# Linear attention stage: three loads issued later, orders of three engines changed

### What is the reference?

```python
SEQ, D_MODEL, DEPTH, GLA_HEADS, GLA_DK, GLA_DV = 2048, 1024, 2, 4, 64, 128
xn = rmsnorm(h, pre_mix_g[i])
gq, gk, gv, gg, glr, dq, dk, dv = split(xn @ w_in[i])     # 256,256,512,512,16,512,512,512
log_a = log_sigmoid(glr @ w_gla_a2[i] + b_gla_a[i]) / 16
o_gla = gla_branch(gq, gk, gv, log_a)                     # state = exp(b_last)*state + k_g^T v
o_gla = rmsnorm(o_gla, gla_norm_g[i]) * silu(gg)
...                                                       # o_dil: softmax attention of dq, dk, dv
h = h + rmsnorm(concatenate([o_gla, o_dil]) @ w_out[i], post_mix_g[i])
```

### What does the change do?

The loads of `wq0` and `wk0` move from `gla_first` into GpSimd's loop over the chunks, at n = 3; the bias table moves there too, at n = 5; the reload of `wbB` moves from n = 10 to n = 11. The orders of TensorE, ScalarE and VectorE in `gla` are permuted, and `_gla_order` with them. No instruction is added or taken away.

```diff
@@ def _gla_order():
-             ("gq", 0), ("gv", 0), ("gv", 1), ("gk", 0), ("gq", 1), ("gk", 1), ("gx", 3),
+             ("gq", 0), ("gv", 0), ("gv", 1), ("gq", 1), ("gk", 0), ("gx", 3), ("gk", 1),
...
-             ("gq", 2, 3), ("oT", 4, 0), ("gv", 4, 4), ("gg", 4, 3), ("gk", 2, 3), ("oT", 4, 1), ("gx", 2, 4),
+             ("gq", 2, 3), ("gv", 4, 4), ("oT", 4, 0), ("gg", 4, 3), ("gk", 2, 3), ("oT", 4, 1), ("gx", 2, 4),
...
-    last = [("fq", 0), ("gv", 14), ("gg", 13), ("fk", 0), ("fq", 1), ("oT", 11), ("gv", 15),
-             ("gg", 14), ("oT", 12), ("gg", 15), ("fk", 1), ("fq", 2), ("fk", 2), ("oT", 13),
+    last = [("fq", 0), ("gv", 14), ("fk", 0), ("gg", 13), ("oT", 11), ("fq", 1), ("gg", 14),
+             ("gv", 15), ("oT", 12), ("gg", 15), ("fk", 1), ("fq", 2), ("oT", 13), ("fk", 2),
@@ TensorE, gla
+            queries(1)
             keys(0)
-            queries(1)
+            decay(3)
             keys(1)
-            decay(3)
...
             for grp in range(3):
+                scores(4 * grp + 1)
                 values(4 * grp + 2)
-                scores(4 * grp + 1)
...
-                states(4 * grp + 2)
                 if grp > 0:
                     output_turned(l, 4 * grp - 1)
+                states(4 * grp + 2)
...
                 queries(2 * grp + 3)
-                output_turned(l, 4 * grp)
                 values(4 * grp + 4)
                 scores(4 * grp + 2)
                 states(4 * grp + 3)
+                output_turned(l, 4 * grp)
...
                 outputs(4 * grp + 2)
+                scores(4 * grp + 3)
                 output_turned(l, 4 * grp + 1)
-                scores(4 * grp + 3)
...
                 keys_turned(2 * grp + 2)
+                keys_turned(2 * grp + 3)
                 scores(4 * grp + 4)
-                keys_turned(2 * grp + 3)
                 gate(4 * grp + 4)
+                output_turned(l, 4 * grp + 2)
                 outputs(4 * grp + 3)
                 states(4 * grp + 4)
-                output_turned(l, 4 * grp + 2)
...
@@ ScalarE, gla
             for grp in range(3):
+                state(4 * grp + 1)
                 gate(4 * grp + 1)
+                decays(2 * grp + 3)
+                state(4 * grp + 2)
                 squares(4 * grp)
-                state(4 * grp + 1)
-                decays(2 * grp + 3)
                 root(4 * grp)
...
@@ VectorE, gla
             cumulated(0)
+            cumulated(1)
             queries(0)
-            cumulated(1)
             values(0)
+            cumulated(2)
+            values(1)
             keys(0)
-            values(1)
             queries(1)
-            cumulated(2)
             keys(1)
+            cumulated(3)
...
@@ GpSimd, gla_first
             dma(out=gnb[:, :, :], in_=gn_d[l:l + 1, :].partition_broadcast(128)).then_inc(d_gn, 16)
-            dma(out=wq0[:, :, :], in_=cols(w_in_d[l], 1552, 128)).then_inc(d_wf, 16)
-            dma(out=wk0[:, :, :], in_=cols(w_in_d[l], 2064, 128)).then_inc(d_wf, 16)
@@ GpSimd, the layer
                 nc.gpsimd.wait_ge(d_hs, 256 * l)
-            dma(out=biasM[:, :, :, :, :], in_=bias_d.rearrange("p (k r a q) -> p k r a q", k=5, r=4, a=2)).then_inc(d_bias, 16)
...
             for n in range(16):
                 if n + 1 < 16:
                     normed_gate(n + 1)
-                if n == 10:
+                if n == 3:
+                    dma(out=wq0[:, :, :], in_=cols(w_in_d[l], 1552, 128)).then_inc(d_wf, 16)
+                    dma(out=wk0[:, :, :], in_=cols(w_in_d[l], 2064, 128)).then_inc(d_wf, 16)
+                elif n == 5:
+                    dma(out=biasM[:, :, :, :, :], in_=bias_d.rearrange("p (k r a q) -> p k r a q", k=5, r=4, a=2)).then_inc(d_bias, 16)
+                elif n == 11:
                     nc.gpsimd.wait_ge(p_gk, (l + 1) * 8)
                     dma(out=wbB[:, :, :], in_=cols(w_in_d[l], 2064, 512)).then_inc(d_wB, 16)
```

More of the change, by code:

```diff
@@ L579, in gla @@
                 keys_turned(2 * grp + 2)
+                keys_turned(2 * grp + 3)
                 scores(4 * grp + 4)
-                keys_turned(2 * grp + 3)
                 gate(4 * grp + 4)
+                output_turned(l, 4 * grp + 2)
                 outputs(4 * grp + 3)
                 states(4 * grp + 4)
-                output_turned(l, 4 * grp + 2)
                 if grp < 2:
                     decay(2 * grp + 5)
+            first_queries(0)
             scores(13)
-            first_queries(0)
             states(13)
             values(14)
+            first_keys(0)
             gate(13)
-            first_keys(0)
             outputs(12)
+            output_turned(l, 11)
             scores(14)
             states(14)
+            outputs(13)
             first_queries(1)
-            output_turned(l, 11)
+            gate(14)
             values(15)
-            outputs(13)
-            scores(15)
-            gate(14)
             output_turned(l, 12)
             gate(15)
+            scores(15)
             first_keys(1)
             first_queries(2)
+            output_turned(l, 13)
             outputs(14)
             first_keys(2)
-            output_turned(l, 13)
             first_queries(3)
+            output_turned(l, 14)
             outputs(15)
-            output_turned(l, 14)
             first_keys(3)
@@ L1042, in gla @@
             decays(1)
+            decays(2)
             softplus(3)
             gate(0)
-            decays(2)
             for grp in range(3):
+                state(4 * grp + 1)
                 gate(4 * grp + 1)
+                decays(2 * grp + 3)
+                state(4 * grp + 2)
                 squares(4 * grp)
-                state(4 * grp + 1)
-                decays(2 * grp + 3)
                 root(4 * grp)
-                squares(4 * grp + 1)
                 if grp > 0:
                     output_turned(l, 4 * grp - 1)
-                state(4 * grp + 2)
+                squares(4 * grp + 1)
                 gate(4 * grp + 2)
-                state(4 * grp + 3)
+                root(4 * grp + 1)
                 output_turned(l, 4 * grp)
-                root(4 * grp + 1)
                 gate(4 * grp + 3)
@@ L1064, in gla @@
                 output_turned(l, 4 * grp + 1)
+                state(4 * grp + 3)
                 root(4 * grp + 2)
-                state(4 * grp + 4)
                 if grp < 2:
@@ L1069, in gla @@
                 gate(4 * grp + 4)
+                output_turned(l, 4 * grp + 2)
+                state(4 * grp + 4)
                 squares(4 * grp + 3)
-                root(4 * grp + 3)
-                output_turned(l, 4 * grp + 2)
                 if grp < 2:
                     softplus(2 * grp + 5)
+                root(4 * grp + 3)
             first_queries(0)
@@ L1084, in gla @@
             gate(14)
+            output_turned(l, 12)
             gate(15)
-            output_turned(l, 12)
             root(13)
+            squares(14)
             first_queries(2)
-            squares(14)
+            output_turned(l, 13)
             root(14)
-            output_turned(l, 13)
             state(15)
+            first_queries(3)
+            squares(15)
             output_turned(l, 14)
-            squares(15)
             root(15)
-            first_queries(3)
             output_turned(l, 15)
@@ L1448, in gla @@
             keys_turned(1)
-            cumulated(3)
             state(0)
@@ L1452, in gla @@
             for grp in range(3):
+                values(4 * grp + 2)
                 state(4 * grp + 1)
-                values(4 * grp + 2)
                 gate(4 * grp + 1)
+                queries(2 * grp + 2)
                 scores(4 * grp + 1)
-                queries(2 * grp + 2)
                 summed(4 * grp)
+                state(4 * grp + 2)
                 values(4 * grp + 3)
-                state(4 * grp + 2)
+                scaled(4 * grp)
                 keys(2 * grp + 2)
-                scaled(4 * grp)
+                summed(4 * grp + 1)
                 queries(2 * grp + 3)
                 gate(4 * grp + 2)
-                summed(4 * grp + 1)
+                state(4 * grp + 3)
                 values(4 * grp + 4)
-                state(4 * grp + 3)
                 scores(4 * grp + 2)
@@ L1471, in gla @@
                 gate(4 * grp + 3)
+                scores(4 * grp + 3)
                 summed(4 * grp + 2)
-                scores(4 * grp + 3)
                 if grp < 2:
                     cumulated(2 * grp + 4)
+                values(4 * grp + 5)
                 scaled(4 * grp + 2)
@@ L1478, in gla @@
                 keys_turned(2 * grp + 3)
-                values(4 * grp + 5)
                 scores(4 * grp + 4)
@@ L1483, in gla @@
                 summed(4 * grp + 3)
-                scaled(4 * grp + 3)
                 if grp < 2:
                     cumulated(2 * grp + 5)
+                scaled(4 * grp + 3)
+            state(13)
             values(14)
             scores(13)
-            state(13)
```

(14 more changed lines are left out.)

### What does the profiler show before the change?

How to read it: one execution, slowest core, us unless ns; L and a number is a source line. 1 busy time by engine, 2 the same in 40 slices (tenths; PEclk the granted TensorE clock), 3 DMA queues, 4 the chain that set the end, 5 groups by cost and what they waited for, 6 DMA issues and landing times.

```text
span 1876.4 us, 33086 instructions; the slowest of 8 cores (1868.3 to 1876.4 us)
## 1 busy us (share of the span) xinstructions
PE 1796.2 (96%) x12096; PEld 891.2 (47%) x12096; DVE 787.3 (42%) x1132; ACT 945.3 (50%) x1598; POOL 147.7 (8%) x148
## 2 busy tenths in 40 slices
PE   5999999899999999999999999989999999999998
PEld 2445555544444444444444545554444444444444
DVE  4587322284330055106575862224733202550075
ACT  6476677775511144016865766777655013431175
POOL 3011000000000000011021120000000000001000
PEclk9999999999999999999999999999999999999999
DMA  9903324724545545564373052366055455556532
GB/s 224 156 1 74 74 52 91 156 88 73 74 68 81 76 71 87 91 103 71 142 143 68 2 97 58 84 100 195 12 80 78 68 77 80 69 89 102 90 90 113
DMA packets 160349, 166.57 MB, mean 89 GB/s; under 512 B 59392, under 2 KB 145568, under 8 KB 159936
## 3 DMA queue, kind: packets, MB, share of 16 engines
q0 software_dynamic: 93808, 95.15, 35.4%
q1 hardware_dynamic: 66384, 69.30, 12.2%
HBM read 236.37 MB, written 23.07 MB: 138 GB/s over the span
## 4 chain that ended last, share of the span: by engine, by line
PE 85%; ACT 6%; issue 5%; DVE 2%; DMA 2%; ACTq 0%; SPq 0%; DVEq 0%; POOL 0%; POOLq 0%
PE pp L373 43%; PE pp L819 23%; PE pp L640 4%; PE pp L762 3%; PE pp L708 3%; PE pp L679 2%; PE pp L666 2%; PE pp L715 1%; DMA wbV<-w_in 1%; ACT ebf L1122 1%; ACT junk L1170 1%; ACT junk L1166 1%; ACT rs L1132 1%; PE pp L852 1%; DVE tmp L1571 1%
## 5 line engine op out<-in xcount | busy, mean ns | idle before, releaser
L1586 DVE SCALAR_TENSOR_TENSOR hidT<-pp,sqr 128x512 bf16<-128x512 f32 x256 | 173.9, 690 | 413.8 <-ACT sqr L1217 413.7
L1217 ACT ACTIVATE sqr<-pp 128x512 f32<-128x512 f32 x256 | 150.8, 595 | 219.8 <-PE pp L373 189.1
L1236 ACT COPY fbuf<-pp 128x512 f32<-128x512 f32 x64 | 37.4, 584 | 388.2 <-PE pp L819 388.2
L819 PE MATMUL pp<-wbA,hidT 128*128 128x512 bf16 x1024 | 224.9, 379 | 0.0
L819 PE MATMUL pp<-wbB,hidT 128*128 128x512 bf16 x1024 | 224.3, 379 | 0.0
L373 PE MATMUL pp<-x2T,wbA 128*128 128x512 bf16 x1024 | 223.6, 379 | 0.0
L373 PE MATMUL pp<-x2T,wbB 128*128 128x512 bf16 x1024 | 223.6, 379 | 0.0
L373 PEld LDWEIGHTS pp<-x2T,wbA 128*128 128x128 bf16 x1024 | 100.2, 98 | 120.8
L373 PEld LDWEIGHTS pp<-x2T,wbB 128*128 128x128 bf16 x1024 | 100.2, 98 | 120.8
L819 PEld LDWEIGHTS pp<-wbB,hidT 128*128 128x128 bf16 x1024 | 100.1, 98 | 119.8
L819 PEld LDWEIGHTS pp<-wbA,hidT 128*128 128x128 bf16 x1024 | 99.7, 98 | 118.6
(11 more groups left out here) (151 smaller groups left out, 2280.1 us busy)
## 6 DMA issues: line engine op xcount, KB each, us to landing
h<-x SPq DMA_DIRECT2D x32, 512.0 KB, 12.4
wbA<-w_mlp_in POOLq DMA_DIRECT2D x16, 1024.0 KB, 10.3
wbB<-w_mlp_in POOLq DMA_DIRECT2D x16, 1024.0 KB, 10.4
wbA<-w_mlp_out POOLq DMA_DIRECT2D x16, 1024.0 KB, 9.6
wbB<-w_mlp_out POOLq DMA_DIRECT2D x16, 1024.0 KB, 9.6
Vn<-v_natural SPq DMA_DIRECT2D x16, 768.0 KB, 6.1
h_between<-h SPq DMA_DIRECT2D x16, 512.0 KB, 2.9
h<-h_between SPq DMA_DIRECT2D x16, 512.0 KB, 14.3
```

Of the source, the lines that this page charges most:

```text
L819: ins = nc.tensor.matmul(bank(OB[tt]), lhsT=hidT[:, blk * 8 + fc, tt * 128:(tt + 1) * 128], rhs=wb[:, fc, :], start=(blk == 0 and fc == 0) ...
L1217: act_(out=sqr[:, q % 2, :], in_=bank(HB[q % 4]), func=AF.Square).then_inc(a_hsq, 1)
L1586: v.scalar_tensor_tensor(out=hidT[:, fb * 4 + q // 2, (q % 2) * 512:(q % 2 + 1) * 512], in0=bank(HB[q % 4]), scalar=0.0, in1=sqr[:, q % 2, ...
```

### How fast was the old version?

| | before |
|---|---|
| time, median of 2 runs | 1877.33 us (1876.76 to 1877.9) |
| the profiled execution's own time | 1877.39 us |
| its span, slowest core | 1876.4 us (all cores 1868.3 to 1876.4) |
| granted TensorE clock by core | 0.989 to 0.993 |
| TensorE busy | 1796.2 us (96%) |
| VectorE, ScalarE busy | 787.3 us (42%), 945.3 us (50%) |
| GpSimd busy | 147.7 us (8%) |
| chain that ended last | TensorE 85%, ScalarE 6%, issue 5%, VectorE 2%, DMA 2% |

### Faster or slower?

About level: a run takes 0.17% less time than it did.

| | before | after |
|---|---|---|
| time, median (25 and 26 runs on the same chips) | 1879.44 us | 1875.94 us |
| ratio after to before, 95% interval | | 0.9983 (0.9976 to 0.9990) |
| the profiled execution's own time | 1877.39 us | 1874.37 us |
| its span, slowest core (all cores) | 1876.4 us (1868.3 to 1876.4) | 1873.3 us (1867.2 to 1873.3) |
| mean span of its eight cores | 1873.5 us | 1870.0 us |

The change makes the kernel faster by 0.17%, 3.2 us of 1879; the interval is 1.9 to 4.5 us. TensorE's busy time stays (1796.2 and 1794.8 us), and so does that of the other engines.

What follows compares the result with a forecast made beforehand. TensorE was taken to bound the kernel where the change acts, busy 143.3 of 150 us in layer 0. From 1877.3 us, 3 us for orders and 1 us for loads came off: 1873.3 us, range 1867 to 1879.

Steps and rivals of the forecast that it cites:

- the two terms that were counted: Whole kernel: 3 us from the new orders' shorter waits and 1 us from moving the weight loads, taken off 1877.3 us.
- the one that was left out: Layer 0's 150 us: clock 0.99 on average, about 1.5 us; denser feeding might keep it at 1.00, counted as nothing.
- TensorE bounds the stage: 50 to 200 us and 970 to 1120 us: no order or load time wins more than idle 6.7 and 5.4 us.
- The new orders shorten the waits by 3 us: Waits for q0T, kd and onat (2.0, 1.6, 1.4 us) may shrink: about 2 us per layer, less one for new waits.
- Two loads out of the way of the input tiles give 1 us: 25 to 50 us, DMA engines full: taking out 512 KB saves 2 us of transfer, TensorE idles only 3.5 us; counted 1 us.
- The hedge: 25 to 50 us: the input tiles may be ahead of the weights anyway, so the loads were counted at only 1 us.
- the bias table is worth nothing: Issued after the last input tile is scaled; nobody waits for it, so moving it gives 0.
- The clock, about 1.5 us: Layer 0's 150 us: average clock 0.99, about 1.5 us; denser feeding might keep it at 1.00, but nothing counted.
- The rival, new waits in each group, 1881 us: TensorE waits about half a microsecond more in each of six groups and twice at the ends; no chance of its own given.

### Why the direction was right and the terms were not

The kernel became 3.2 us faster (ratio 0.9983, interval 0.9976 to 0.9990), where 4 us were forecast, and 1875.9 us lies in the forecast range. That the two numbers lie so close is luck: the two terms that were counted came out 3.2 us too large together, and the one that was left out makes up for most of it. The time itself was forecast as 1873.3 us, 2.6 us too low, mostly because the kernel before, 1877.3 us in the two runs known then, took 1879.4 us in the median of 25. Below, "the stage" is the linear attention, from its first low-rank product to the first product of the attention behind it, and cores at the granted clock of 0.81, which the last part tells of, are left out.

- **TensorE bounds the stage, so at most its idle time of 5 to 7 us per layer can be won.** Right as a bound on the waits: the kernel lost none of its 1795 us of TensorE work. But a clock fall is not idle time, and the loss by it stands outside this bound.
- **The new orders shorten the waits by 3 us.** This term was mis-sized. On cores whose clock stayed up the stage went from 135.4 to 134.8 us in layer 0 and from 135.4 to 135.2 us in layer 1: 0.8 us in both. The wait for kd ahead of the first scores fell from 1.6 to 0.9 us, which fits the 0.6 us of layer 0; that it fell alike in layer 1, where only 0.2 us came of it, no run explains. With the end of the stage put back to its old order the stage was 134.8 us too, so the new end shortened nothing: of the 3.4 us of idle time that stood there within 6 us, 1.8 us remain, and 1.1 us lie three us earlier.
- **Two loads out of the way of the input tiles give 1 us.** Wrong. With the loads moved alone, all orders as before, the cores took 0.4 +- 0.4 us longer, and the linear attention began at 63.0 us, beside 63.1 us with the loads in their old place and the new orders. The hedge, that the input tiles may be ahead of the weights, fits this; no run tests it. That the bias table is worth nothing held: with the loads moved the DMA share from 80 to 90 us went from 1.00 to 0.00, and TensorE's busy time there stayed 8.40 us.
- **The clock, about 1.5 us, is named but not counted.** This was the step that failed, and it carries at least half of the gain. In the kernel before, the granted clock fell to its lower level behind the two gaps of 1.4 and 2.0 us at the end of the stage of layer 0, on five of eight cores, and behind the gap of 1.6 us at its start on two; after, on none. One fall costs up to 1.7 us: eight products took 3.51 us instead of 1.89 us, and 0.89 over 15 us is 1.65 us. Over all profiles of this case, in layer 0, the old gaps at the end were followed by a fall on 18 of 22 cores and the new or filled ones on 0 of 26; the start's gap of 1.6 us on 6 of 20, the shorter or filled one on 0 of 28. In layer 1 the old gaps were the same and a fall followed less often: on 8 of 24 cores at the end (2 of 32 with the new or filled ones) and on 6 of 28 at the start (0 of 28). At 1.7 us each that is 1.9 us in layer 0 and 0.8 us in layer 1 for a mean core.
- **The rival, new waits in each group, 1881 us.** It did not come: inside the groups TensorE idled 1.4 us from 92 to 180 us before and 0.8 us after on most cores.

The main cause is therefore: new orders of TensorE, ScalarE and VectorE, through shorter waits (0.8 us) and, at least as much, through a clock that no longer falls behind its gaps. What shows the clock best is the kernel before with useless products put in at its three gaps: no wait ended earlier and its stages became 2 us longer in sum, yet the cores took 1.6 +- 0.3 us less and the granted clock over all of them rose from 0.9902 to 0.9929. With the orders changed alone, the loads in their old place, the cores took 2.1 +- 0.4 us less, and their clock was 0.9911. The filled kernel gives a price, by an estimate: 3.6 us for a clock higher by 0.0027, or 1.3 us for each 0.001. At that price the higher clock of the new orders is worth 1.2 to 1.3 us, and with the 0.8 us of waits that makes the 2.1 us measured. The counts of falls, at 1.7 us each, give more, 2.7 us, and with the waits 3.5 us. The split is worked out from clocks and traces; the runs had too much scatter to time each part by itself.

The Trainium skill (TensorE: Matmul & The Clock Gate, section "A second HAM failure mode: psum-queue depth-cycling") says that a TensorE which idles briefly but often enough between groups of products can swing between its two clock levels, and that the price shows in throughput. The traces agree: in layer 0, gaps of 1.4 and 2.0 us with 2.6 us of work between them were followed by a fall on most cores, at 96% busy.

### What carries over to other kernels?

Where TensorE is nearly always busy, read the granted clock in narrow windows and on every core, not as an average of the slowest one: a 0.99 over 150 us hid falls of 1.7 us each. Idle time is not worth its length alone: behind gaps of 1.6 us, or of 1.4 and 2.0 us close together, a clock fall came on top on many cores, with the gaps at most 1.3 us long or filled it hardly did (on 2 of 58 cores at the end of the stage). So shortening or spreading the longest gaps can gain even where the stage gets no shorter by it; which of the two counts, these runs don't tell. Before counting on moved loads, look for a wait that names them: here none did, and they gave nothing.

### What did the runs show of the hardware?

Cores with the same gaps did not all fall: behind the start's gap of 1.6 us 6 of 20 did in layer 0 and 6 of 28 in layer 1, behind the end's gaps of 1.4 and 2.0 us 18 of 22 and 8 of 24. What decides it on a core, and why layer 1 falls less often, is open. A fall also appears on cores whose DMA engines are idle (0.83 at a DMA share of 0.00).

On the chips of the experiments a third value was frequent, a granted clock of 0.81 for a whole linear attention stage, on pairs of cores at a time. With only the end of the stage changed, core 4 had it in layer 0 but not in layer 1:

```profile
50.00:200.00 150.00, 145.82 (x808) 70.08 (x822) 95.87 (x192) 83.36 (x174) 20.08 (x17) 0.84 0.39 67
970.00:1120.00 150.00, 144.42 (x940) 74.53 (x958) 110.02 (x204) 90.02 (x177) 23.64 (x18) 1.00 0.42 77
```

It made the stage 19 us longer (156.7 us where undisturbed cores took 137.5) and came to changing pairs of cores. The Trainium skill (TensorE: Matmul & The Clock Gate, Part 1) knows a peak-current limiter at 13/16 of the clock, 0.81, and says that it takes a whole die. The value agrees; the extent does not, since with only the orders changed cores 4 and 5 stood at 0.81 while cores 6 and 7 of the same die stayed at 1.00, and here the measurement decides.
